# Differential attention: small operations moved from VectorE to GpSimd, and the order of the exponentials reversed

### What does this kernel compute?

```python
def one_block(q_blk):                      # 128 queries, all keys
    s = jnp.einsum('bhcqd,bhckd->bhcqk', q_blk, k_all).astype(jnp.float32) * scale
    p = jax.nn.softmax(s, axis=-1)
    a = p[:, :, 0] - lam * p[:, :, 1]      # two components, c = 0 and 1
    return jnp.einsum('bhqk,bhkd->bhqd', a.astype(v_all.dtype), v_all)
```

### What does the change do?

GpSimd gets a list of its own for the attention (double_pool): it multiplies the maxima by the norm factor (scale_top) and forms the ratio of the sums (ratio), and between those it does the output weights' low parts, 1024 numbers at a time, after u = 3, 5, 6, 7, where before it did them on their own. VectorE keeps the maximum, the reciprocal and the STT; it raises a new semaphore at_row after each maximum and each reciprocal, and waits for at_ratio before the STT. top_number and inverse_number give the count of at_row that each step waits for. ScalarE takes the second component's exponentials first, and VectorE takes 1/s1 as soon as these are done. The eight loads at the start share two semaphores instead of four, and a load now waits for the one two before it.

```diff
@@ -384,7 +384,7 @@
         vec_t, cols_ready, cond_ready = sem("vec_t"), sem("cols_ready"), sem("cond_ready")
         lam_mul, lam_sum, lam_e = sem("lam_mul"), sem("lam_sum"), sem("lam_e")
         xt_done, x_ready = sem("xt_done"), sem("x_ready")
-        first_landed = [sem(f"first_landed{k}") for k in range(4)]
+        first_landed = [sem(f"first_landed{k}") for k in range(2)]
         first_bias = sem("first_bias")
         mod_landed = sem("mod_landed")
         mod_sum, mod_copied, mod_cols = sem("mod_sum"), sem("mod_copied"), sem("mod_cols")
@@ -430,6 +430,7 @@
         l_spread, l_wide = sem("l_spread"), sem("l_wide")
         uq_in, ukv_in, m_f, ctx_landed = sem("uq_in"), sem("ukv_in"), sem("m_f"), sem("ctx_landed")
         in_tile, in_free = sem("in_tile"), sem("in_free")
+        at_row, at_ratio = sem("at_row"), sem("at_ratio")
         n_first, dve_step, pool_step = sem("n_first"), sem("dve_step"), sem("pool_step")
         o_t, o_copied, stored = sem("o_t"), sem("o_copied"), sem("stored")
 
@@ -619,12 +620,12 @@
             sp.dma_start(const[:, :], a["const"]).then_inc(const_in, 16)
 
             def load_first_mod(i):
-                if i >= 4:
-                    sp.wait_ge(first_landed[i % 4], 16)
+                if i >= 2:
+                    sp.wait_ge(first_landed[i % 2], 16 * (i // 2))
                 j = mods_first[i][1]
                 sp.dma_start(first_w[i].rearrange("p (k n) -> p k n", n=256),
                              w_mod[0][:, 256 * j:256 * j + 256].rearrange("(k p) n -> p k n", p=P)
-                             ).then_inc(first_landed[i % 4], 16)
+                             ).then_inc(first_landed[i % 2], 16)
 
             def load_pair(m):
                 l, p = m
@@ -1201,7 +1202,7 @@
                 if u >= 2:
                     act.wait_ge(at_t, turn_number(l, u - 1))
                 col = tok_all[l] // P * v["h"] + v["q"] // P
-                for c, total in ((0, sums[:, col:col + 1]), (1, small[:, u % 2, 3:4])):
+                for c, total in ((1, small[:, u % 2, 3:4]), (0, sums[:, col:col + 1])):
                     at = double_at(u, v, c)
                     act.activation(exps(u)[:, c, 0:v["nk"]], ps[:, at:at + v["nk"]], ACT.Exp,
                                    bias=small[:, u % 2, c:c + 1], accum_out=total,
@@ -1281,6 +1282,41 @@
 
             return first, rest
 
+        def top_number(l, u):
+
+            return comp_base[l] + (2 * u if u > 1 else 2 * u + 1)
+
+        def inverse_number(l, u):
+
+            return comp_base[l] + min(2 * u + 3 if u else 2, 2 * len(units[l]) - (len(units[l]) - 1 - u))
+
+        def double_pool(pool, l, weights):
+            us = units[l]
+
+            def scale_top(u):
+                v, tops = us[u], small[:, u % 2, 0:2]
+                pool.wait_ge(at_row, top_number(l, u))
+                pool.tensor_tensor(tops, tops, qk_root[:, v["h"], v["q"] // P, :], ALU.mult).then_inc(at_max, 2)
+
+            def ratio(u):
+                v, sm = us[u], small[:, u % 2, :]
+                col = tok_all[l] // P * v["h"] + v["q"] // P
+                pool.wait_ge(at_row, inverse_number(l, u))
+                pool.wait_ge(at_exp, comp_base[l] + 2 * u + 2)
+                pool.tensor_scalar(sm[:, 5:6], sums[:, col:col + 1], sm[:, 4:5], lam[:, l:l + 1], ALU.mult, ALU.mult
+                                   ).then_inc(at_ratio, 1)
+
+            scale_top(0)
+            ratio(0)
+            scale_top(1)
+            for u in range(len(us)):
+                if u:
+                    ratio(u)
+                if u + 2 < len(us):
+                    scale_top(u + 2)
+                if u in (3, 5, 6, 7):
+                    weights((3, 5, 6, 7).index(u))
+
         def double_dve(dve, l, link, background, k_tile):
             us = units[l]
 
@@ -1289,17 +1325,15 @@
                 dve.wait_ge(at_s, comp_base[l] + 2 * u + 2)
                 at, tops = double_at(u, v, 0), small[:, u % 2, 0:2]
                 apart = double_at(u, v, 1) - at
-                link(dve.tensor_reduce(tops, ps[:, at:at + 2 * apart].rearrange("p (c k) -> p c k", c=2)[:, :, 0:v["nk"]],
-                                       AXX, ALU.max, negate=True))
-                dve.tensor_tensor(tops, tops, qk_root[:, v["h"], v["q"] // P, :], ALU.mult).then_inc(at_max, 2)
+                dve.tensor_reduce(tops, ps[:, at:at + 2 * apart].rearrange("p (c k) -> p c k", c=2)[:, :, 0:v["nk"]],
+                                  AXX, ALU.max, negate=True).then_inc(at_row, 1)
 
             def combine(u):
                 nk, v = us[u]["nk"], us[u]
                 e0, e1, sm = exps(u)[:, 0, 0:nk], exps(u)[:, 1, 0:nk], small[:, u % 2, :]
-                col = tok_all[l] // P * v["h"] + v["q"] // P
-                dve.wait_ge(at_exp, comp_base[l] + 2 * u + 2)
-                link(dve.reciprocal(sm[:, 4:5], sm[:, 3:4]))
-                link(dve.tensor_scalar(sm[:, 5:6], sums[:, col:col + 1], sm[:, 4:5], lam[:, l:l + 1], ALU.mult, ALU.mult))
+                dve.wait_ge(at_exp, comp_base[l] + 2 * u + 1)
+                dve.reciprocal(sm[:, 4:5], sm[:, 3:4]).then_inc(at_row, 1)
+                dve.wait_ge(at_ratio, unit_base[l] + u + 1)
                 dve.scalar_tensor_tensor(e0, e1, sm[:, 5:6], e0, ALU.mult, ALU.add).then_inc(at_a, 1)
 
             top(0)
@@ -1880,15 +1914,16 @@
 
         @block.gpsimd
         def _(pool):
-            def split_lo(n, s, floats):
+            def split_lo(n, s, floats, first=0, last=None):
 
                 lo, hi = (early_lo, early_hi) if n in early_blocks else (w_lo[:, slot(n), :], w_hi[:, slot(n), :])
-                for at in range(0, floats, PIECE):
+                for at in range(first, last or floats, PIECE):
                     if at in (0, first_share(floats)):
                         pool.wait_ge(hi_ready, 2 * n + (2 if at else 1))
                     end = min(floats, at + PIECE)
                     ins = pool.tensor_tensor(lo[:, at:end], raw[:, s, at:end], hi[:, at:end].bitcast(F32), ALU.subtract)
-                ins.then_inc(lo_ready, 1)
+                if end == floats:
+                    ins.then_inc(lo_ready, 1)
 
             steps = [0]
 
@@ -1979,10 +2014,16 @@
                     for t in (1, 0):
                         windows(t)
                     pool.wait_ge(lo_ready, base_out[l])
+                def out_weights(i):
+
+                    split_lo(base_out[l] + i // 2, i // 2, KD * 256, 1024 * (i % 2), 1024 * (i % 2) + 1024)
+
                 if l < 2:
                     pool.engine_nop().then_inc(pooled, 1)
-                for b in range(2):
-                    split_lo(base_out[l] + b, b, KD * 256)
+                    double_pool(pool, l, out_weights)
+                else:
+                    for b in range(2):
+                        split_lo(base_out[l] + b, b, KD * 256)
                 for b in range(2, 4):
                     split_lo(base_out[l] + b, b % 2, KD * 256)
                 for b_up, b_down, g0, g in ffn_blocks(l):
@@ -2971,7 +3012,7 @@
             def first_products(i):
 
                 at = FIRST_AT[i % 3]
-                pe.wait_ge(first_landed[i % 4], 16 * (i // 4 + 1))
+                pe.wait_ge(first_landed[i % 2], 16 * (i // 2 + 1))
                 if i >= 3:
                     pe.wait_ge(mod_saved, i - 2)
                 for k in range(KD):
```

### What did one profiled run look like?

The page is one execution under the profiler, slowest core; times in us unless marked ns, Lnnn a source line. Parts: engine busy times, 40 slices in busy tenths (PEclk is TensorE's granted clock), DMA queues, the critical chain, the costliest instruction groups (busy, mean ns, idle before and its releaser), DMA issues.

```text
span 2414.0 us, 32032 instructions
## 1 busy us (share of the span) xinstructions
PE 2364.1 (98%) x13406; PEld 1995.8 (83%) x13406; DVE 1322.8 (55%) x1812; ACT 830.5 (34%) x1358; POOL 844.8 (35%) x615
## 2 busy tenths in 40 slices
PE   8999899999999999999899999999999999999999
PEld 4889778888888888889688878888988689888888
DVE  4998677545544443697757655655563455211223
ACT  3235653211111112435743233225353454222223
POOL 2005203233233333213134544544553104444453
PEclk9999899999999999999999999999999999999999
DMA  8332204134253533222133545642113102233232
GB/s 265 124 105 78 82 7 131 51 125 139 71 151 114 149 91 110 62 79 69 38 106 109 170 148 151 189 157 71 53 36 105 35 1 71 87 98 103 79 101 75
DMA packets 309234, 240.60 MB, mean 100 GB/s; under 512 B 10693, under 2 KB 304832, under 8 KB 309088
## 3 DMA queue, kind: packets, MB, share of 16 engines
q1 hardware_dynamic: 308676, 238.42, 32.6%
q10 hardware_dynamic: 414, 0.13, 0.0%
HBM read 232.23 MB, written 2.10 MB: 97 GB/s over the span
## 4 chain that ended last, share of the span: by engine, by line
PE 86%; DVE 6%; ACT 3%; POOL 2%; DMA 1%; issue 1%; SPq 1%; DVEq 0%; ACTq 0%; POOLq 0%
PE ps L3082 57%; PE ps L3122 7%; PE ps L1412 5%; PE ps L1147 2%; PE ps L3211 2%; PE ps L1432 1%; DVE conv_acc L1329 1%; PE ps L1107 1%; PE ps L853 1%; DVE h_lo L2524 1%; PE ps L803 1%; ACT probs L1206 1%; PE ps L880 1%; PE ps L1510 1%; DVE xg L2534 1%
## 5 line engine op out<-in xcount | busy, mean ns | idle before, releaser
L1890 POOL TENSOR_TENSOR w_lo<-raw,w_hi 128x512 fp32r<-128x512 f32 (+1 forms) x488 | 687.4, 1439 | 1219.2 <-ACT w_hi L2006 1219.2
L3082 PE MATMUL ps<-h_hi,w_hi 128*128 128x512 f32 (+1 forms) x1704 | 551.0, 369 | 2.6 <-POOL w_lo L1890 1.6
L3082 PE MATMUL ps<-h_hi,w_lo 128*128 128x512 f32 (+1 forms) x1704 | 541.5, 364 | 0.0
L3082 PE MATMUL ps<-h_lo,w_hi 128*128 128x512 f32 (+1 forms) x1704 | 541.4, 363 | 0.0
L2006 ACT ACTIVATE w_hi<-raw 128x1024 fp32r<-128x1024 f32 (+2 forms) x308 | 272.7, 932 | 414.0 <-PE ps L3082 306.3
L3082 PEld LDWEIGHTS ps<-h_hi,w_hi 128*128 128x128 f32 x1704 | 287.0, 188 | 59.3 <-issue 2.5
L3082 PEld LDWEIGHTS ps<-h_hi,w_lo 128*128 128x128 f32 x1704 | 287.1, 188 | 55.8
L3082 PEld LDWEIGHTS ps<-h_lo,w_hi 128*128 128x128 f32 x1704 | 287.1, 188 | 54.8 <-issue 0.2
L2393 ACT ACTIVATE xg<-ps 128x512 f32<-128x512 f32 (+1 forms) x66 | 44.2, 669 | 623.7 <-PE ps L3082 457.4
L2671 DVE SCALAR_TENSOR_TENSOR mod_w<-mod_w,cond 128x512 f32<-128x512 f32 x217 | 209.2, 964 | 3.5
L3082 PE MATMUL ps<-hid_hi,w_hi 128*128 128x512 f32 x632 | 209.1, 370 | 0.0
(11 more groups left out here) (446 smaller groups left out, 4026.4 us busy)
## 6 DMA issues: line engine op xcount, KB each, us to landing
mod_w<-in_w_mod SPq DMA_DIRECT2D x72, 1024.0 KB, 9.6
raw<-in_w_ffn_in SPq DMA_DIRECT2D x88, 512.0 KB, 5.3
raw<-in_w_in SPq DMA_DIRECT2D x54, 512.0 KB, 4.9
raw<-in_w_ffn_out SPq DMA_DIRECT2D x48, 384.0 KB, 3.9
raw<-in_w_out SPq DMA_DIRECT2D x24, 512.0 KB, 4.6
raw<-in_w_gate SPq DMA_DIRECT2D x22, 512.0 KB, 4.0
raw<-in_w_up SPq DMA_DIRECT2D x22, 512.0 KB, 5.4
raw<-in_w_down SPq DMA_DIRECT2D x24, 384.0 KB, 3.7
```

What stands on the lines that cost most here:

```text
L1890: ins = pool.tensor_tensor(lo[:, at:end], raw[:, s, at:end], hi[:, at:end].bitcast(F32), ALU.subtract)
L3082: ins = pe.matmul(ps[0:m, at:at + tw], weight(part, k, cols), v[:, held[k] if held else k, t0:t0 + tw], start=(at_k == 0 and j == 0 and no ...
```

### What were the times without the change?

| | |
|---|---|
| time, median of 3 runs (lowest to highest) | 2418.77 us (2412.89 to 2420.14) |
| the profiled execution | 2415.84 us, its span 2414.0 us |
| mean granted TensorE clock | 0.993 of full speed |
| attention of layer 0 | about 219 to 330 us of the span |
| attention of layer 1 | about 1119 to 1205 us of the span |
| busy share of the span | PE 98%, DVE 55%, ACT 34%, POOL 35% |

### What was expected?

TensorE, busy for 98% of the span, was taken as the bound. Terms 6 + 2 + 0.3 - 0.1 + 1 = +9.2 us on 2415.84 gave 2425.0, plus 2.9 for the runs' median: 2428.0 us, range 2417 to 2441.

### Did it help?

Change in run time: +0.48%.

The changed kernel takes 2426.41 us (median of 8 runs, 2424.30 to 2435.40), the kernel before 2415.43 in the runs beside it. The ratio is 1.0048, 95% interval 1.0035 to 1.0061: slower, by 11.0 us; the forecast was 9.2 more. The profiled execution has a span of 2425.2 us, 11.2 more than before.

What follows compares the result with a forecast made beforehand.

Steps and rivals of the forecast that it cites:

- Pieces ahead of the ratio: Both attentions: VectorE waits for two weight pieces queued before GpSimd's ratio; 6 us in layer 1, 2.0 in layer 0.
- full overlap: Layer 1, u = 3 and 5: if GpSimd's pieces and VectorE's split overlap fully, 1.4 us less loss.
- The exchange: Every attention unit: scaling (0.34) and ratio (0.45) on GpSimd instead of VectorE, worth nothing; -0.3 to +1.9 us a unit.
- Rival (c): GpSimd's small operations are dear, so VectorE's loop paces all 40 units; 12 us more, 2440; chance 0.11.
- rival (a): Relief of VectorE counts: some 24 units gain 0.26 us each; -5, so 2414, faster; chance 0.12.
- rival (b): Stalls at u = 3 and 5 vanish, clock holds, layer 0's loss is absorbed; about +4, 2423; chance 0.19.
- First scaling: Layer 0's start: the first scaling queues behind GpSimd's pooling windows and now releases the first exponentials; +0.3 us.
- Clock: Attentions: emptier TensorE stretches lower its granted clock; +1 us, between 0 and 3 in either layer, -3 possible in layer 0.
- The start: Initial loads on two semaphores instead of four: TensorE and later weight loads see nothing, 0; up to +4 us.

Runs made afterwards that it cites:

- doubled: The changed kernel with each pair of weight pieces in GpSimd's loop computed twice; 2443.4 us, 17 us more than the changed kernel.
- no_pieces: The changed kernel without GpSimd's weight pieces inside the two attentions, waits and signals kept; median 2420.7 us, 2416.5 at equal clock.
- behind_ratio: The changed kernel with the two weight pieces moved behind ratio(u) and ahead of scale_top(u+2); 2421.7 us.
- both_mended: The changed kernel with the weight pieces behind ratio(u), ahead of scale_top(u+2), and the table of exponentials loaded early; 2415.7 us.
- on_vector: The kernel before with only the exponentials' order reversed and the reciprocal earlier, scaling and ratio still on VectorE; 2416.4 us, ratio 0.9999.
- table_early: The changed kernel with one small unused exponential behind the convolution's Silu, so ScalarE loads its table early; 2422.1 us.
- filled: The changed kernel with TensorE's idle time ahead of units 6 and 7's transposes filled by identity transposes, both layers; 2426.0 us.

### Why was the prediction right, and where it was off?

At equal clock the changed kernel stands 2422.8 - 2415.2 = 7.6 above before; the other 3.1 of 10.7 go with its lower clock. The signs that the prediction named came: VectorE idle for 3.1 us ahead of the combinations of units 7 and 8 in both layers, the ratio right behind two pieces, layer 1 6.6 us longer (5 to 8 were named) and layer 0 2.2 (about 2), with both profiles' clock falls in these figures.

*Pieces ahead of the ratio.* The mechanism was right, and doubled, no_pieces and behind_ratio show it. Its size was 8.0 (layer 1 6, layer 0 2); measured 2422.8 - 2416.5 = 6.3, less the 0.8 that the same pieces cost before, 5.5, uncertain by 0.8. The mis-sized part is the claim that VectorE's split and the pieces beside it come nearly one after the other: scaling and pair took 1155.43 to 1159.11, 3.7 us, where the working had 0.34 + 1.55 + 2.49 = 4.4, and the same at the second place. So 0.7 of the split's 1.55 ran beside the pieces, a good two fifths, which makes 1.4 for both places. The prediction named 1.4 for full overlap; by its own terms that would be 2 x 1.55 = 3.1. Unit 7's combination ends 4.65 late in layer 1 (1176.58, less the 7.60 by which this layer's first exponentials come late, 1133.16 against 1125.56; before, 1164.33), not 6.1. One unit on, the forecast looks nearly exact, but for another reason: unit 8's transposes begin 6.55 late (1183.85, before 1169.70), 6.7 in the working; VectorE had the unit ready at 1182.43, and the rest is the values at the low clock ahead of them on TensorE. For layer 0 the working took the pairs at u = 3 and 5 to cost nothing. VectorE does wait there, 2.67 and 1.41 us for GpSimd's ratio; what that cost can't be told apart from the clock.

*The exchange.* Forecast 0 with 0.34 and 0.45; measured 0.19 and 0.34 on GpSimd (the scaling up to 0.77 beside VectorE's split), 0.63 with both hand-overs, VectorE's pitch 3.38 beside 3.37, and 0.5 us over the kernel, not told from nothing. Rival (c) fell with the 0.34, rival (a) with no_pieces and both_mended, and rival (b) with the waits ahead of units 4 and 6 in layer 1, 2.65 and 2.64, which should have vanished. The Trainium skill ("GPSIMD Engine Reference", section "Engine selection") gives its factor of two for two-input operations and calls one-input work roughly line-rate. At this size the factor does not show: the two-input product took 0.19 where VectorE took 0.16. The prediction's estimate from that page doubled the tensor_scalar too; it took 0.34 where VectorE took 0.27.

*First scaling.* Forecast +0.3, measured 39.80 - 38.18 = +1.6. The step failed by what it left out: the scaling also releases the table load, whose 1.28 us had been hidden behind the same windows. The rows for it were in the trace of before.

*Clock.* Forecast +1 (to 3 in each layer), measured 3.1, uncertain by over 1. The fall between 1160 and 1185 came as said, and 2.3 us came back at the end of layer 1 (its last values took 2.86 us, before 5.15). In layer 0, where the prediction thought that the clock could also come back sooner, the profile has 0.50 from 265 to 280. How much of that the pieces bring is not shown: on_vector, with no piece ahead of a ratio, has 0.50, 0.84 and 0.68 there. Not foreseen either: the falls at 230 to 240 and 335 to 345. The first goes with the late table: five of the six profiles of the changed kernel without the early table have it, and none of the other seven. The second comes in on_vector as well (325 to 340). Mean clocks don't settle it: no_pieces and table_early, with one cost gone each, have 0.9910, both_mended 0.9919, each uncertain by some 0.0007. Whether one edit can save these 3 us stays open: filled raised the mean clock and gained nothing.

*The start.* Forecast 0: GpSimd's first window of layer 0 begins at 187.36 on the mean of eight profiles with two semaphores, at 187.23 in five with four. SP does wait: its third load is issued at 8.04 instead of 6.22. The two issues there then take 7.01 us instead of 9.14, and the next one begins at 15.09 instead of 15.40, so nothing follows from the wait. The 0.9 in the profile of after lies within the spread of these profiles (186.0 to 188.9).

So the change came out 1.5 to 1.8 us above its forecast of 9.2 (10.7 by the means, 11.0 by the medians) by errors that cancel: waits 2.5 too dear; table, clock and exchange 3.9 too cheap. The time came 1.6 below the forecast 2428.0, because that stood on a median of three runs, 2418.77, where the eight beside the change gave 2415.43. From this base the same sum would have made 2424.6. That the forecast lay so near is luck in both respects; that the pieces would be the largest cost is not.

### What carries over to other kernels?

An operation moved to an in-order engine brings with it everything that is queued there: look at what stands between the two halves of a hand-over, and put long work behind the second half, where the partner is busy by itself (here 5 us of 11). When the releaser of a first activation changes, look for the table load beside it. And moving work off an engine that is not in the chain of waits gained nothing here, packed as its timeline was.

### What did the runs show of the hardware?

Undisturbed, a product of 128x2 takes GpSimd 0.19 to 0.20 us and a tensor_scalar of 128x1 0.34, against 0.16 and 0.27 on VectorE; beside VectorE's split the product took 0.50 to 0.77 (after). Beside VectorE's work two pieces of 128x512 take 3.2 to 3.4 us instead of 2.49, and a combination of 128x768 2.01 instead of 1.02 (behind_ratio). One kernel's span varies by up to 19 us from run to run (before: 2405.5 to 2424.7 in 80 runs), and nearly all of it goes with the mean granted clock, 0.997 to 0.988; in the profiles most of the falls lie in the two attentions and right behind them, a few near 1850 and 2035 us.
